# Page numbers loaded once, branch projections as rounded products, and eight gate projections moved into local attention's decode

**Profiler page.** The page is one execution under the profiler, slowest core; times in us unless marked ns, Lnnn a source line. Parts: engine busy times, 40 slices in busy tenths (PEclk is TensorE's granted clock), DMA queues, the critical chain, the costliest instruction groups (busy, mean ns, idle before and its releaser), DMA issues. The chain is left out here.

```text
span 2987.5 us, 57263 instructions
## 1 busy us (share of the span) xinstructions
PE 2584.6 (87%) x23978; PEld 2254.7 (75%) x23978; DVE 1221.3 (41%) x1856; ACT 841.3 (28%) x1308; POOL 186.3 (6%) x276
## 2 busy tenths in 40 slices
PE   4978989977997779999958889889779977899998
PEld 3868978554996558999957789786549965599998
DVE  4464432341775532222345544333426654332223
ACT  1432022531333522211123320235313334221111
POOL 0012010200110000000000220101001100000000
PEclk9989779996998979999979886899879989899999
DMA  4201622075233092455232025330742321925552
GB/s 135 70 17 35 198 80 78 30 225 164 75 86 99 9 286 90 168 208 181 92 108 71 3 73 161 94 94 15 237 144 78 89 87 39 266 89 179 191 207 73
DMA packets 256946, 345.48 MB, mean 116 GB/s; under 512 B 31800, under 2 KB 215322, under 8 KB 255100
## 3 DMA queue, kind: packets, MB, share of 16 engines
q1 hardware_dynamic: 256684, 341.76, 36.8%
HBM read 322.65 MB, written 102.68 MB: 142 GB/s over the span
## 5 line engine op out<-in xcount | busy, mean ns | idle before, releaser
L410 PE MATMUL ps<-x_hi,w_hi 128*128 128x272 f32 x2656 | 792.4, 298 | 43.1 <-DVE w_lo L390 40.0
L410 PE MATMUL ps<-x_hi,w_lo 128*128 128x272 f32 x2656 | 779.2, 293 | 0.0
L410 PE MATMUL ps<-x_lo,w_hi 128*128 128x272 f32 x2656 | 777.9, 293 | 0.0
L410 PEld LDWEIGHTS ps<-x_hi,w_hi 128*128 128x128 f32 x2656 | 513.7, 193 | 55.0 <-issue 35.9
L410 PEld LDWEIGHTS ps<-x_lo,w_hi 128*128 128x128 f32 x2656 | 513.9, 193 | 1.7
L410 PEld LDWEIGHTS ps<-x_hi,w_lo 128*128 128x128 f32 x2656 | 512.7, 193 | 0.0
L390 DVE TENSOR_TENSOR w_lo<-ring,w_hi 128x2048 fp32r<-128x2048 f32 (+3 forms) x148 | 224.9, 1533 | 395.2 <-ACT w_hi L380 376.8
L380 ACT CAST w_hi<-ring 128x2048 fp32r<-128x2048 f32 (+3 forms) x148 | 188.0, 1290 | 410.0 <-DMA ring<-in_w_in_dram 291.0
L427 PE MATMUL ps<-w_hi,x_hi 128*128 128x256 f32 (+1 forms) x480 | 136.7, 285 | 10.1 <-DVE x_lo L2517 10.1
L427 PE MATMUL ps<-w_hi,x_lo 128*128 128x256 f32 (+1 forms) x480 | 137.1, 286 | 0.0
L427 PE MATMUL ps<-w_lo,x_hi 128*128 128x256 f32 (+1 forms) x480 | 136.2, 284 | 0.0
(11 more groups left out here) (349 smaller groups left out, 4123.8 us busy)
## 6 DMA issues: line engine op xcount, KB each, us to landing
ring<-in_w_in_dram SPq DMA_DIRECT2D x58, 1024.0 KB, 5.5
c_rows<-in_cache_c_kv_dram SPq DMA_DIRECT2D x40, 768.0 KB, 15.2
ring<-in_w_in_dram SPq DMA_DIRECT2D x58, 512.0 KB, 4.2
out_c_kv_sample_dram<-in_cache_c_kv_dram SPq DMA_DIRECT2D x16, 1524.0 KB, 19.5
pages_early<-in_cache_b_k_dram SPq DMA_DIRECT2D x64, 256.0 KB, 3.3
pages_early<-in_cache_b_v_dram SPq DMA_DIRECT2D x64, 256.0 KB, 3.3
c_rows<-in_cache_c_kv_dram SPq DMA_DIRECT2D x32, 384.0 KB, 11.6
b_qkv<-in_cache_b_v_dram SPq DMA_DIRECT2D x40, 256.0 KB, 3.3
```

The lines of the kernel that those rows point to most:

```text
L410: last = pe.matmul(o[:, half, 0:HALF], self.w[w][:, i % 2, k, c * P:(c + 1) * P], self.x[x][:, k, half * HALF:(half + 1) * HALF], start=(k ...
```

**Timings so far.**

| | us |
|---|---|
| runs | 2985.2, 2991.88, 2997.33; median 2991.88 |
| the profiled execution, its own time | 2989.15 |
| its span in the trace | 2987.5 |

**Reference program.**

```python
xn = rms_norm(x, norm_w)
pa, za, b_qkv, zb, c_qkv, zc, m = split(xn @ w_in)
ya = rwkv7_mix(pa, ...) * silu(za)                   # branch A, width 512
yb = stick_breaking(b_qkv, paged cache) * silu(zb)   # branch B, width 512
yc = dilated_windows(c_qkv, window caches) * silu(zc)  # branch C, width 384
gm = sigmoid(m).reshape(b, t_len, 3, D_MODEL)
merged = gm[0] * (ya @ w_br_a) + gm[1] * (yb @ w_br_b) + gm[2] * (yc @ w_br_c)
x = x + merged @ w_out
```

**Change tried.** Three parts, all within one layer's code, so that each acts twice.

1. *Page numbers.* The page table is stored in SBUF turned (four sequences' numbers of one page beside each other) by two DMAs of single numbers. `page_numbers(ch)` is apart from `load_pages`; in B's last block each chunk's numbers are read once, ahead of the wait for the slot, and kept in registers for the values.
2. *Branch products.* `branch_products` replaces the float32 `channel_products` for `w_br_*`: the gated branches are rounded and split into `y_hi`, `y_lo` (11 tiles: 11 casts on ACT, 11 subtractions on DVE), the branch weights go through `Split` as well, and PE makes three one-pass products. The output stage no longer waits for all gated branches ahead of the merge, but for `y_lo` ahead of the first branch chunk. The residual's tiles share memory with `ya` and `yb` and are loaded inside the merge.
3. *Gates of A and B.* The eight gate units leave the output stage. Their weights are eight chunks of 128 columns (`gate_ab`), and each is computed in C's decode: two ahead of the first block (`GATES_FIRST`), one each after key steps 4, 7 and 11, one between scores and values, one inside the first half's values and one ahead of the second half. ACT takes each with silu and rounds the weights of the gate two further on; DVE multiplies the branch and makes the remainder. C's slots go from 9 to 8, and the score banks are shared by both halves.

The diff, cut to its core:

```diff
-plan("gate", cut("w_in", ZA0, A_WIDTH) + cut("w_in", ZB0, B_WIDTH) + cut("w_in", ZC0, C_WIDTH))
+plan("gate_ab", [("w_in", z0 + j * P, P, KT) for z0 in (ZA0, ZB0) for j in range(4)])
+plan("gate_c", cut("w_in", ZC0, C_WIDTH))
...
+            def branch_products(self, pe, n, y, k0):
+
+                i, kts = self.chunks.index(n), CHUNKS[n][3]
+                pe.wait_ge(self.w_lo, self.ready(i))
+                for c in range(CW // P):
+                    o = unit_begin(pe)
+                    for half in range(2):
+                        for k in range(kts):
+                            for j, (x, w) in enumerate(((0, 0), (1, 0), (0, 1))):
+                                last = pe.matmul(o[:, half, 0:HALF], self.w[w][:, i % 2, k, c * P:(c + 1) * P],
+                                                 y[x][:, k0 + k, half * HALF:(half + 1) * HALF],
+                                                 start=(k == 0 and j == 0), stop=(k == kts - 1 and j == 2))
+                    last.then_inc(products_done, 1)
...
+            numbers = {}
             for m in range(6, 2 * NCH):
                 used = m - NSLOT
+                if m % NCH not in numbers:
+                    numbers[m % NCH] = page_numbers(m % NCH)
...
-                load_pages(sp, m)
+                load_pages(sp, m, numbers[m % NCH])
...
-    NSLOT = 9
+    NSLOT = 8
...
+    GATES_AFTER_KEYS = {4: 2, 7: 3, 11: 4}
+    GATES_FIRST, GATE_BETWEEN, GATE_IN_VALUES, GATE_BEFORE_SECOND = (0, 1), 5, 6, 7
+    VALUES_BEFORE_GATE = 4
...
+    def gate_product(pe, f):
+        split.channel_tile(pe, g0 + f, 0)
+
+    def gate_silu(a, f):
+
+        if f >= 2:
+            a.wait_ge(gated, f - 1)
+        o = e.unit_wait(a)
+        a.activation(halves(gate[:, f % 2]), o[:, :, 0:HALF], ACT.Silu).then_inc(e.taken(), 1)
+        split.weights_hi(a, f + 2)
+
+    def gate_branch(v, f):
+
+        u = gate_unit + f
+        y = e.ya[:, f] if f < 4 else e.yb[:, f - 4]
+        v.wait_ge(e.products_taken[u % 2], u // 2 + 1)
+        v.tensor_tensor(y, y, gate[:, f % 2], ALU.mult).then_inc(gated, 1)
+        split.weights_lo(v, f + 2)
...
+            def gate_chunk(f):
+
+                e.load_chunks(sp, g0 + f + RING, g0 + f + RING + 1)
+
             for i, (kv, half, (g, r, _)) in enumerate(loads):
+                if i == NSLOT:
+                    for f in GATES_FIRST:
+                        gate_chunk(f)
...
+            for f in GATES_FIRST:
+                gate_product(pe, f)
             turn(0)
...
+                if n in GATES_AFTER_KEYS:
+                    gate_product(pe, GATES_AFTER_KEYS[n])
...
-            pe.wait_ge(gated, 11)
...
-                    e.channel_products(pe, e.weights(pe, n), CW, CHUNKS[n][3], branches[i // 2][0])
+                    if n == a0 + 1:
+                        pe.wait_ge(y_lo, 11)
+                    split.branch_products(pe, n, y_split, 4 * (i // 2))
...
             for n in range(12):
-                u = u0 + 11 + 4 * n
+                u = u0 + 3 + 4 * n
                 take(u, ACT.Sigmoid)
                 take(u + 1, ACT.Sigmoid)
-                split.weights_hi(a, 6 + n + 2)
+                split.weights_hi(a, m0 + 2 * n + 2)
+                split.weights_hi(a, m0 + 2 * n + 3)
```

More of the change, by code:

```diff
@@ L1385, in _ @@
         def _(sp):
-            sp.dma_start(pages[0:1, :], e.I["page_table"].rearrange("b n -> (b n)").unsqueeze(0)).then_inc(pt_in, 16)
-            sp.wait_ge(pt_in, 16)
+            with nc.allow_non_contiguous_dma("64 page numbers, turned to one row of four batches per page"):
+                for half in range(2):
+                    sp.dma_start(pages[0:1, 4 * N_PAGES * half:4 * N_PAGES * (half + 1)].rearrange("o (n b) -> o n b", b=4),
+                                 e.I["page_table"][4 * half:4 * half + 4, :].rearrange("b n -> n b").unsqueeze(0)).then_inc(pt_in, 16)
+            sp.wait_ge(pt_in, 32)
             for m in range(4):
-                load_pages(sp, m)
+                load_pages(sp, m, page_numbers(m))
             e.prefetch(sp, "proj_b")
@@ L2236, in stage_windows @@
     masks_in, qcb_clear, qcb_done = [e.sem("cd_" + s) for s in ("masks_in", "q_clear", "q")]
+    gate = e.sb("gate_ab", [P, 2, NT], c=c2)
+    g0, g1 = PLAN["gate_ab"]
+    split = e.Split(list(range(g0, g1)), c2, P, "gate_ab")
+    gated = e.sem("cd_gated")
+    S_BANK, Y_BANK, F_BANK = 4, 4, 5
+    GATES_AFTER_KEYS = {4: 2, 7: 3, 11: 4}
+    GATES_FIRST, GATE_BETWEEN, GATE_IN_VALUES, GATE_BEFORE_SECOND = (0, 1), 5, 6, 7
+    VALUES_BEFORE_GATE = 4
     (k_mm, takeA, takeD, s_mm, mx_done, p_done, n_done, y_mm, own_done, f_mm, f_done) = [e.sem("cd_" + s) for s in
@@ L2338, in _ @@
                         R = slice(32 * b4, 32 * b4 + 32)
-                        last = pe.matmul(ps[R, 4 + half, 0:C_WIDTH], PTd[:, t, R], slots[i % NSLOT][:, b4, :], start=(t == 0), stop=False)
+                        last = pe.matmul(ps[R, Y_BANK, 0:C_WIDTH], PTd[:, t, R], slots[i % NSLOT][:, b4, :], start=(t == 0), stop=False)
                     if t == NB - 1:
@@ L2392, in _ @@
             v.wait_ge(masks_in, 16 * len(DECODE_MASKS))
+            for f in GATES_FIRST:
+                gate_branch(v, f)
             for i in range(1, K0, 2):
@@ L2423, in stage_output @@
     a0, a1 = PLAN["merge"]
-    split = e.Split(list(range(*PLAN["gate"])) + list(range(a0, a1, 2)) + list(range(*PLAN["out"])), c)
+    split = e.Split(list(range(*PLAN["gate_c"])) + list(range(a0, a1)) + list(range(*PLAN["out"])), c)
+    m0, out0 = 2, 26
     with nc.Block() as block:
@@ L2442, in _ @@
         def _(pe):
-            for n in range(*PLAN["gate"]):
+            for n in range(*PLAN["gate_c"]):
                 split.channel_products(pe, n)
-            pe.wait_ge(gated, 11)
             for n in range(a0, a1):
@@ L2460, in take, with round_branch @@
                 a.activation(halves(gate[:, u % 2]), e.pair(u)[:, :, 0:HALF], func).then_inc(e.products_taken[u % 2], 1)
+            def round_branch(j):
+                if j >= 8:
+                    a.wait_ge(gated, j - 7)
+                a.copy(y_split[0][:, j], branch_tile(j)).then_inc(y_hi, 1)
             split.weights_hi(a, 0)
             split.weights_hi(a, 1)
-            for j in range(11):
+            for j in range(8):
+                round_branch(j)
+            for j in range(3):
                 if j >= 2:
@@ L2479, in _ @@
                 a.copy(split.x[0][:, k, :], merged[:, k, :]).then_inc(x_hi, 1)
-            for i in range(20, 22):
+            for i in range(out0 + 2, out0 + 4):
                 split.weights_hi(a, i)
```

121 lines of the change are left out of this document (86 added, 35 removed).

**Effect.** New time over old: 0.9836, so faster.

The changed kernel took **2944.28 us** (median of 4 runs, 2934.46 to 2948.97), the kernel before 2993.01 beside it (4 runs, 2985.2 to 2997.33): a ratio of 0.9836, 95% interval 0.9803 to 0.9868. Faster by over 0.5%, inside the range, 13 us under the forecast of 2957.

The account below looks back on a forecast made before the run. PE bounds the merge at its rate, waits for SP's pages in B's values, and DMA is full in C's decode. 2989.15 - 24 - 30 + 19 = 2954, so 2957 for a median; range 2914 to 2985.

Parts of the forecast that it names:

- pages: B's values: the last ten chunks lose SP's page-number reads, 12 us less a layer, -24; turned table counted as 0.
- merge: Output stage: one-pass branch products bring the merge to 215 us a layer, 14 and 16 us less, -30.
- gates that leave: Output stage: eight gate units and the wait for the last gated branch go, -49.7 us a layer.
- gates that come: C's decode: eight gates and their follow-up work on ACT and DVE add +59.1 us a layer.
- Rival C: B's pages: DMA can't exceed 238 GB/s with 2 KB pieces, so pages give 0; 2981 us, chance 0.08.
- rival D: Merge stalls on weights, ACT, DVE and ring serving 24 chunks, not 12: 4 us more each round, 2973 and up; chance 0.10.
- to the first scores: C's decode ahead of the first block: two gates, then waiting for ACT's copies behind gate 3's cast, +20.5 us a layer.
- to the last score: C's decode: gates after key steps 4, 7 and 11, with waits behind them and table reloads, +24.6 us a layer.
- to the first value: C's decode between scores and values: one gate partly filling PE's 3.50 us wait, then its follow-up work, +4.7 us a layer.
- to the output stage: C's values: a gate inside +6.0, one ahead of the second half +6.2, both halves at the faster clock -2.9 us a layer.
- Rival A: C's decode: gates fit, gate 3's weights not held up or ACT's tails hidden; 14 less a layer, 2929 us; chance 0.27.
- Rival B: C's decode: each gate starts after a stall and runs at 1.2 GHz, 5.0 us more each, 3037 us; chance 0.05.

Follow-up runs that it names:

- the late cast: Changed kernel with the cast and remainder of gate 3's weights moved behind six key blocks' copies, ahead of gate 2's own: 2908.57 us, 0.9739.
- the earlier weights: Changed kernel with SP issuing the weights of gates 3 and 4 behind four blocks of C's cache instead of eight: 2926.26 us, 0.9794.

**Why the prediction was right, and where it was off.**

| term, us for both layers | predicted | in the traces |
|---|---|---|
| pages | -24 | -35.4 |
| merge | -30 | -30.3 |
| wait ahead of the output projection | not in the sum | +2.8 |
| gates that leave | -99.4 | -100.5 |
| gates that come | +118.2 | +121.2 |
| sum | -35 | -42 (spans: -43.8) |

**Pages: right in kind, too small.** This is the term that was mis-sized, 12 us a layer for 17.4 and 18.0. Two things are in it. The turned table had 0: the numbers' read became cheaper for every chunk, 0.30 us where it took 0.86, alone worth 15 us in both layers and 3.1 us a layer on top of reading once. And reading once, which the 12 us stood for, gave 14.4 without the turned table (fourth column). The rate on which the 12 us rested, 335 GB/s at a full share, was 387. It had been carried over from the mean of C's decode, 284, and this is a mean of unlike stretches (before; order of columns as in the earlier trace rows):

```profile
1050.00:1056.00 6.00, 5.56 (x23) 4.00 (x24) 1.67 (x3) 1.55 (x4) 0.00 (x0) 0.50 1.10 216
1060.00:1064.00 4.00, 3.76 (x64) 2.69 (x64) 1.67 (x3) 1.44 (x3) 0.00 (x0) 1.00 1.06 373
```

The good end of the term, 14 us, was set by PE's own pace from 689.99 and was passed as well: the second half of the values began at 687.40, 2.6 us sooner, and not every page took the 1.82 us charged. Rival C, a bound at 238 GB/s, is out.

**Merge: right to half a us.** 215 us a layer were forecast, 214.9 and 214.8 measured, with 1.10 us of wait where 1.3 were charged; rival D did not come. The missed step is the place behind the merge: DVE now makes an output chunk's remainder (2.29 us from 1407.48) ahead of the last two products and sums of the merge, which end 3.1 us behind PE where it was 1.6 before, and the projection starts 1.4 us later per layer.

**Gates: the stall and the sum right, two steps off against each other.** "PE makes two gates, then waits some 14 us for ACT's copies" was 13.93 and 14.12 us, with the cast waiting for `ring` in ACT's row. The cause was shown, not only seen: the late cast removed the wait with no DMA moved, and the earlier weights halved it with no cast moved. The net of all gates was +10.5 and +10.2 a layer, against +9.4. By steps of the decode, us a layer:

| added | predicted | first layer | second layer |
|---|---|---|---|
| to the first scores | +20.5 | +20.1 | +20.5 |
| to the last score | +24.6 | +21.0 | +19.7 |
| to the first value | +4.7 | +5.2 | +5.3 |
| to the output stage | +9.3 | +14.7 | +14.6 |

The second row was too high because the kernel before had a pause just ahead of its last scores, for which the profile shows no wait and which the changed kernel lacks, 2.85 us in the first layer and 4.24 in the second; with it the row is 23.9 in both. The waits behind the gates were 0.49 + 0.86, 0.49 + 0.86 and 1.77 + 0.67 us where 1.3 each were charged, and 1.45 where the exponential reloads its table. The failed step is in the last row, the clock: "with PE kept busy both should be at the faster level, about 4.8". First before, then changed:

```profile
1099.86 0.34 PE L2322 MATMUL ps<-ck_new_t,cq_blocks 128*32 128x32 f32 x8 [2.85 <-issue]
```
```profile
1161.78 6.36 PE L2416 MATMUL ps<-c_rows,c_weights_t 128*32 128x384 f32 x56 [0.68 <-issue]
```

The halves' values took 6.41 and 6.36 us, not 4.8, and the gate ahead of the second half 7.6 instead of 6.0. So 5.4 us were missing in one step and 3.6 and 4.9 too many in another: that their sum came within 1.1 us is partly luck.

**Rival A** (the gates fit) was false of this kernel, and its condition was the right one: with the weights no longer in the way it would have given 2929. The run that removed the wait gave 2908.57, 20 less: 11.4 of that is the pages' surplus over the forecast, and the decode became 5.4 us a layer shorter than the 14 charged for the wait, most of it clock, against 2.8 for the wait ahead of the output projection. Even there the gates bring little: 50.6 us leave the output stage of the first layer and 41.2 more stand in its decode than without gates, where the two in front alone bring 12.2 for 5.7. Of this rival's two good ends, 2912 in the list and 2914 in the range, neither is its sum: 4 us for the pages and 8 for the merge make 2917.

**Rival B** (gates at 1.2 GHz) did not come as a whole, but its mechanism did in part. The first two gates began behind 1.96 idle us and ran at 0.43 us a record, 0.23 apart, from 1025.2 to 1028.4, then at 0.29; the one between scores and values took 6.8 us, the one ahead of the second half 7.8, a third of its records at the lower clock; the other four took 6.3. The same was seen in both layers. It makes some 3 to 4 us a layer, not the 40 of the rival. The blocks behind the stall ran at 0.50 too, but that was in the sum, since 3.16 us a block is a pace at 0.50 (window from 1050 to 1056 above). **Rival D**'s own price was short: 4 us in each round are 16 a layer and 32 in all, 2989 and not 2973.

**The table's reload.** ACT between scores and values in the changed kernel:

```profile
1129.91 1.28 ACT L2292 ACT_TABLE_LOAD   x1 [2.96 <-PE ps L411]
1131.21 0.62 ACT L2292 ACTIVATE gate_ab<-ps 128x544 f32<-128x544 f32 x1
```

1.30 us from the start of the load to the start of the activation, as in the earlier trace rows. The Trainium skill (ScalarE: Activation LUTs, What ACT_TABLE_LOAD costs) gives some 2.66 us for a switch, a drain included; this trace doesn't agree where the switches lie on the path, and the measurement decides: the term came out by the row.

**What to carry to other kernels.**

Work moved into another stage's idle time brings its own servants: count each instruction in the in-order queues of the engines that copy, cast and load for it, and ask of each what its wait holds up; here a cast that could have been done six blocks later cost more than the gates could bring. Fill first the waits that end with a transfer: two gates there cost 5.7 us for 12, while the wait that ended with DVE came back behind the filler nearly whole, since the filler's own follow-up goes through the same engines. And time a whole edit and each of its parts: this one was faster as a whole while one of three parts lost 13 to 20 us.

**What the runs showed of the hardware.**

- SP's read of four page numbers into registers took 0.30 us when they lay beside each other and 0.86 us when they lay 8 numbers apart. That it was worth so much was not expected.
- At a full DMA share the rate still varied: 387 GB/s for pages in pieces of 2 KB (680 to 690 us, changed kernel, share 1.04), 216 and 373 GB/s for C's blocks in pieces of 1.5 KB (1050 to 1056 and 1060 to 1064 us, before, shares 1.10 and 1.06).
- After 13.9 idle us PE's granted clock was 0.50 for the next 6 us, and after 6.4 idle us in the run with the weights ahead of half the blocks as well; after 0.43 us, with two gates ahead of the same blocks, it was 1.00. After 1.96 idle us the first gates began at 0.53 in the changed kernel (1025 to 1028) and at 1.00 with the late cast (1022 to 1025): these runs don't show why.
